# Five groups of narrow float32 products placed side by side in parts of the matrix engine's array

**Profile.** The page is one execution under the profiler, slowest core; times in us unless marked ns, Lnnn a source line. Parts: engine busy times, 40 slices in busy tenths (PEclk is TensorE's granted clock), DMA queues, the critical chain, the costliest instruction groups (busy, mean ns, idle before and its releaser), DMA issues.

```text
span 2717.5 us, 26882 instructions
## 1 busy us (share of the span) xinstructions
PE 2486.2 (91%) x10689; PEld 1408.1 (52%) x10689; DVE 958.0 (35%) x1629; ACT 450.6 (17%) x858; POOL 49.3 (2%) x63
## 2 busy tenths in 40 slices
PE   9999999999999999999999999988889998665656
PEld 4546754464548864558876654433335765221213
DVE  5452454555561454552235642111123242000002
ACT  1101311011111221112223420000002131000001
POOL 0000000000000000011000100000000000000000
PEclk9999999999999999999999999999999999888788
DMA  7458663663459564567422279999997328999998
GB/s 281 144 212 277 222 234 137 227 234 126 170 206 300 176 216 140 216 183 158 145 90 76 103 270 407 421 422 422 422 422 257 109 93 343 421 421 422 422 421 350
DMA packets 239078, 700.95 MB, mean 258 GB/s; under 512 B 16952, under 2 KB 126696, under 8 KB 192296
## 3 DMA queue, kind: packets, MB, share of 16 engines
q1 hardware_dynamic: 231776, 686.73, 66.8%
q10 hardware_dynamic: 5088, 8.33, 0.9%
q0 software_dynamic: 2112, 4.46, 0.9%
HBM read 695.30 MB, written 4.06 MB: 257 GB/s over the span
## 4 chain that ended last, share of the span: by engine, by line
PE 75%; DMA 20%; DVE 2%; SPq 1%; issue 1%; ACT 0%; ACTq 0%; POOL 0%; DVEq 0%
PE bank L589 73%; DMA ring<-moe_w 19%; PE bank L598 2%; SPq L3682 1%; DMA ring<-ada_w 0%; ACT AR L3013 0%; DVE AR L1904 0%; DMA AR<-vec 0%; DVE AR L1901 0%; DVE AR L2506 0%; DVE AR L2780 0%; DVE H L1904 0%; DVE AR L2888 0%; DVE AR L2779 0%; DVE XC L1907 0%
## 5 line engine op out<-in xcount | busy, mean ns | idle before, releaser
L589 PE MATMUL bank<-ring,AR 128*32 128x512 f32 (+3 forms) x3656 | 895.9, 665 | 195.8 <-DMA ring<-moe_w 188.6
L589 PEld LDWEIGHTS bank<-ring,AR 128*32 128x32 f32 (+2 forms) x3656 | 329.1, 150 | 716.5 <-issue 685.1
L589 PE MATMUL bank<-H,ring 128*128 128x256 f32 (+3 forms) x2288 | 513.6, 386 | 1.8 <-DVE H L1904 0.8
L589 PEld LDWEIGHTS bank<-H,ring 128*128 128x128 f32 (+2 forms) x2288 | 423.5, 188 | 85.4 <-issue 25.8
L3013 ACT ACTIVATE AR<-bank 128x512 f32<-128x512 f32 (+3 forms) x306 | 174.9, 576 | 1681.8 <-PE bank L589 1108.2
L589 PE MATMUL bank<-AR 128*128 128x512 f32 (+15 forms) x1456 | 402.9, 446 | 15.0 <-DVE AR L2871 6.2
L589 PE MATMUL bank<-ring,H 128*128 128x256 f32 (+3 forms) x1536 | 407.1, 500 | 1.1 <-DVE H L1904 0.6
L1901 DVE TENSOR_TENSOR AR<-AR,bank 128x512 f32<-128x512 f32 (+2 forms) x156 | 97.1, 624 | 763.5 <-PE bank L589 762.3
L589 PEld LDWEIGHTS bank<-ring,H 128*128 128x128 f32 (+1 forms) x1536 | 228.2, 170 | 153.8 <-issue 115.9
L589 PEld LDWEIGHTS bank<-AR 128*128 128x128 f32 (+7 forms) x1456 | 208.8, 184 | 161.7 <-issue 133.6
L1901 DVE TENSOR_TENSOR SX<-ring 128x1024 f32<-128x1024 f32 (+3 forms) x48 | 78.0, 1624 | 287.5 <-PE bank L589 263.6
(11 more groups left out here) (145 smaller groups left out, 938.1 us busy)
## 6 DMA issues: line engine op xcount, KB each, us to landing
ring<-moe_w SPq DMA_DIRECT2D x364, 1024.0 KB, 15.2
ring<-ffn_w SPq DMA_DIRECT2D x104, 1024.0 KB, 9.5
ring<-ada_w SPq DMA_DIRECT2D x48, 1024.0 KB, 5.5
ring<-m_w_in SPq DMA_DIRECT2D x26, 1024.0 KB, 11.9
ring<-ffn_w SPq DMA_DIRECT2D x32, 768.0 KB, 7.6
ring<-even_w_in SPq DMA_DIRECT2D x24, 1024.0 KB, 6.4
AR<-moe_w SPq DMA_DIRECT2D x18, 512.0 KB, 7.6
ring<-m_w_out SPq DMA_DIRECT2D x8, 1024.0 KB, 11.5
```

The source lines that it names most:

```text
L589: ins = pe.matmul(o, lhsT, rhs, start=start, stop=stop, skip_group_check=True)
```

**Starting point.**

| | us |
|---|---|
| median of 3 runs | 2720.47 |
| lowest to highest | 2719.14 to 2724.95 |
| span of the profiled execution | 2717.5 |
| TensorE busy | 2486.2 (91%) |
| VectorE busy | 958.0 (35%) |
| ScalarE busy | 450.6 (17%) |
| chain that ended last, through PE | 75% |
| chain that ended last, through DMA | 20% |

**Reference program.**

```python
# block 1, first mixer: the low-rank gate input (rank 16) and its up-projection
z = h @ w_in                                             # (256, 1024) @ (1024, 2576)
q, k, v, g, lr, xr, xg = jnp.split(z, MIX0_SPLITS, axis=-1)
log_f = jax.nn.log_sigmoid((lr @ gla_gate_up + gla_gate_bias).astype(jnp.float32)) / GLA_GATE_TEMP

# block 2, even layer, neighbourhood attention: the bias of a window
col_bias = rpb[:, :, col_idx - cols[:, None] + (NA_WIN_COLS - 1)]

# block 2, odd layer: rotary key (32 wide), latent keys (64 of 128 per head), retention scores
cq, ckv, kr, rq, rk, rv, rg = split_cols(h @ w_in, widths)
...
kvh = (rms_norm(ckv_, kv_norm) @ w_ukv).reshape(n + (MLA_HEADS, MLA_NOPE_DIM + MLA_V_DIM))
...
k_rope_all = jnp.concatenate([apply_axial_rope(kr, ang_r, ang_c), krc], axis=1)
...
inner = jnp.einsum('bhij,bhjv->bhiv', jnp.einsum('bhid,bhjd->bhij', qb, kb) * decay_in, vb)
```

**Change tried.** The gate input and the rotary key are sums over eight chunks of 128 features. After the change, four chunks go to four groups of 32 columns of the array, and each group holds its own partial sum in 32 partitions of the bank. For the gate input, the partial sums are added by the up-projection itself, whose weights are loaded four times into 128 partitions with zeros between; for the rotary key, an added product with a selector matrix adds them. The bias rows have 32 rows of depth: the one-hot table is spread over four row groups by four loads, the bias table is copied to three more row groups, and four products are issued to four banks in turn. The latent keys of an odd head go to columns 64 to 127, and two heads are issued in turn. The retention scores of heads 2 and 3 use rows 0 to 63 and 64 to 127 and are issued in turn, ahead of the output of head 1. The evictions follow in place and order.

```diff
--- before.py
+++ after.py
@@ -357,7 +357,7 @@
 
         SHIFT = area(19316, KT)
         CTXIN = area(12288, 2, D)
-        HOT = area(14336, GRID * GRID)
+        HOT = area(14336, GRID * GRID // 4)
         NB = area(8192, GRID * GRID)
         RPBT = area(18432, 56)
 
@@ -976,16 +976,23 @@
                 norm_sum("mix0", S)
                 modulation(5, 6)
                 first = H_AT["mix0"] - 8
-                features("lr", [0], S, cols=16, first=first)
+                w = flat(chunk(KT, 16))
+                b = fill("lr", 0)
+                for k in range(KT):
+                    pe.wait_ge(h_ready, first + k + 1)
+                    r, m = 32 * (k % 4), 32 if k < KT - 1 else 16
+                    mm(bank[b][r:r + m, 0:S], w[:, 16 * k:16 * k + m], H[:, k, 0:S], k < 4, k >= KT - 4,
+                       full[b] if k == KT - 1 else None)
+                done_with_chunk()
                 features("k0", [1], S)
                 features("q0", [2], S)
                 tokens("v0a", [3], 2)
                 tokens("v0b", [4], 2)
                 emptied(pe, "lr")
-                pe.wait_ge(small_in, 16 * 5)
+                pe.wait_ge(small_in, 16 * 8)
                 b = fill("gate", 5)
                 for j in range(2):
-                    mm(bank[b][:, j * S:(j + 1) * S], GUP[0:16, j * P:(j + 1) * P], LR[0:16, :],
+                    mm(bank[b][:, j * S:(j + 1) * S], GUP[:, j * P:(j + 1) * P], LR,
                        j == 0, True, full[b] if j == 1 else None)
                 features("xr0", [6], S)
                 features("xr1", [7], S)
@@ -1162,10 +1169,12 @@
 
                 def bias_rows(n):
 
-                    b = fill(f"hot{n}", 4 + n % 3)
+                    bs = [fill(f"hot{2 * r + n}", 4 + r) for r in range(4)]
                     for j in range(2):
-                        mm(bank[b][0:56, j * S:(j + 1) * S], RPBT[0:32, :], HOT[0:32, n * 512 + j * S:n * 512 + (j + 1) * S],
-                           j == 0, True, full[b] if j == 1 else None)
+                        for r, b in enumerate(bs):
+                            mm(bank[b][0:56, j * S:(j + 1) * S], RPBT[32 * r:32 * r + 32, :],
+                               HOT[32 * r:32 * r + 32, n * 512 + j * S:n * 512 + (j + 1) * S],
+                               j == 0, True, full[b] if j == 1 else None)
 
                 def operands(kind, h, c):
 
@@ -1336,11 +1345,10 @@
                         if c == 1:
                             late_sum("between", 7)
                         if c == 2:
-                            pe.wait_ge(hot_in, 16 * 9)
-                        if c in (2, 3, 5, 6):
-                            n = (2, 3, 5, 6).index(c)
-                            bias_rows(2 * n)
-                            bias_rows(2 * n + 1)
+                            pe.wait_ge(hot_in, 16 * 12)
+                            pe.wait_ge(sig("bias_copies"), 3)
+                        if c in (2, 5):
+                            bias_rows(c // 5)
                         if c == 4:
                             late_sum("even", 7)
                     for name in IN_CHUNKS[0:6]:
@@ -1381,12 +1389,16 @@
                     for k in range(KT):
                         pe.wait_ge(h_ready, H_AT["odd"] - KT + k + 1)
                         mm(bank[b][:, :], w[:, k, 0:P], H[:, k, :], k == 0, k == KT - 1, full[b] if k == KT - 1 else None)
-                    b = fill("kr", 2)
+                    b = fill("kr4", 2)
                     for k in range(KT):
-                        mm(bank[b][64:96, :], w[:, k, P:P + 32], H[:, k, :], k == 0, k == KT - 1,
+                        r = 32 * (k % 4)
+                        mm(bank[b][r:r + 32, :], w[:, k, P:P + 32], H[:, k, :], k < 4, k >= 4,
                            full[b] if k == KT - 1 else None)
                     done_with_chunk()
                     features("rq", [3], S)
+                    emptied(pe, "kr4")
+                    b = fill("kr", 2)
+                    mm(bank[b][64:96, :], const("sel4"), KR, True, True, full[b])
                     features("rk.", [4, 5], 2 * S)
                     tokens("rv0.", [6, 7], 4)
 
@@ -1425,11 +1437,13 @@
                     features("rg0", [7], S)
                     features("rg1", [0], S)
                     w = chunk(1, D)[:, 0, :].rearrange("p (h a) -> p h a", a=P)
-                    for h in range(8):
-                        b = fill(f"kn.{h}", (h + 1) % 8)
+                    for pair in range(4):
+                        heads = [(h, fill(f"kn.{h}", (h + 1) % 8)) for h in (2 * pair, 2 * pair + 1)]
                         for j in range(2):
-                            mm(bank[b][0:64, j * S:(j + 1) * S], w[:, h, 0:64], CKV[:, j * S:(j + 1) * S], j == 0, True,
-                               full[b] if j == 1 else None)
+                            for h, b in heads:
+                                r = 64 * (h % 2)
+                                mm(bank[b][r:r + 64, j * S:(j + 1) * S], w[:, h, 0:64], CKV[:, j * S:(j + 1) * S], j == 0, True,
+                                   full[b] if j == 1 else None)
                     for t in range(4):
                         b = fill(f"vm{t}", 4 + t)
                         for j in range(2):
@@ -1442,14 +1456,15 @@
                     for n in range(4):
                         emptied(pe, f"qr{n}")
                     idle_products(0)
-                    def ret_scores(h):
-                        r, j = 64 * (h % 2), h // 2
+                    def ret_scores(*heads):
                         for n in range(2):
-                            b = fill(f"rs{h}.{n}", 2 * (h % 2) + n)
+                            bs = [(h, fill(f"rs{h}.{n}", 2 * (h % 2) + n)) for h in heads]
                             for i in range(2):
                                 kt = 2 * n + i
-                                mm(bank[b][:, i * S:(i + 1) * S], RK[r:r + 64, j, kt * P:(kt + 1) * P], RQ[r:r + 64, j, :],
-                                   i == 0, True, full[b] if i == 1 else None)
+                                for h, b in bs:
+                                    r, j = 64 * (h % 2), h // 2
+                                    mm(bank[b][:, i * S:(i + 1) * S], RK[r:r + 64, j, kt * P:(kt + 1) * P], RQ[r:r + 64, j, :],
+                                       i == 0, True, full[b] if i == 1 else None)
 
                     def ret_output(h):
                         emptied(pe, f"rs{h}.0")
@@ -1482,9 +1497,8 @@
 
                     attention("mla", first_scores)
                     ret_output(0)
-                    ret_scores(2)
+                    ret_scores(2, 3)
                     ret_output(1)
-                    ret_scores(3)
                     ret_output(2)
                     ret_output(3)
                     emptied(pe, "mla.o5")
@@ -2297,7 +2311,7 @@
                 step(min0_minus(LC[:, 0:4], lam, LC[:, 8:12]))
                 step(ts(LC[:, 0:4], LC[:, 0:4], 8.0, ALU.mult))
                 ts(LC[:, 4:8], LC[:, 0:4], -1.0, ALU.mult).then_inc(sig("lam_ready"), 1)
-                take("lr", LR[0:16, :], lambda b: b[0:16, 0:S])
+                take("lr", LR, lambda b: b[:, 0:S])
                 take("k0", K0)
                 b = filled(dve, "gate")
                 ts(Z0[:, 0, :], bank[b][:, 0:S], column("gla_gate_bias", 0), ALU.add)
@@ -3401,7 +3415,7 @@
                     def bias_rows(n):
                         take(f"hot{n}", NB[0:56, n * 512:(n + 1) * 512], view=lambda b: b[0:56, :])
 
-                    for n in range(4):
+                    for n in range(0, 8, 2):
                         bias_rows(n)
                     projection("vd0", 1)
                     root("even")
@@ -3409,7 +3423,7 @@
                     f(LAM[:, 0:2], LAM[:, 0:2], ACT.Exp).then_inc(sig("lam_exp"), 1)
                     add_shift(0, 0, (0,), 0)
                     projection("vd1", 1)
-                    for n in range(4, 8):
+                    for n in range(1, 8, 2):
                         bias_rows(n)
                     projection("qn0", 1)
                     projection("qn1", 1)
@@ -3484,8 +3498,9 @@
 
                     load_decay(0)
                     load_decay(1)
+                    take("kr4", KR, view=lambda b: b[:, :])
+                    take("rq", RQ)
                     take("kr", KR[64:96, :], view=lambda b: b[64:96, :])
-                    take("rq", RQ)
                     emptied(act, "cq")
                     f(CSQ[:, 0:512], flat(CQ), ACT.Square).then_inc(sig("csq"), 1)
                     emptied(act, "ckv")
@@ -3508,7 +3523,7 @@
                         take(f"rg{n}", RG[:, 2 * n:2 * n + 2, :], ACT.Silu)
                     logs()
                     for h in range(1, 8, 2):
-                        take(f"kn.{h}", KM[0:64, h, :], view=lambda b: b[0:64, :])
+                        take(f"kn.{h}", KM[0:64, h, :], view=lambda b: b[64:128, :])
                     for t in range(4):
```

(16 more changed lines are left out.)

**Effect.** New time over old: 0.9936, so faster.

The kernel with the change takes 2703.99 us (median of five runs, 2702.83 to 2704.99) against 2720.47 us before (five runs, 2719.14 to 2724.95). The ratio is 0.9936, with a 95% interval from 0.9926 to 0.9947: 16.5 us less, and the five runs of either kernel lie clear of each other. The table ahead of the change counts the first three runs of the kernel before; two more gave the same median. The span of the profiled execution went from 2717.5 to 2701.0 us.

What follows compares the result with a forecast made beforehand. The matrix engine was taken as the limit where all five groups run, with only the expert stages waiting for weights. Five savings sum to 17 us, less 1.5 us for new waits: 2705 us predicted, range 2700 to 2713.

Steps and rivals of the forecast that it cites:

- gate input: Gate input products on the matrix engine: 16 x 0.222 = 3.6 us become about 1.2, 2.4 us saved.
- rotary key: Rotary key products: 7.1 us become 16 x 0.113 = 1.8, plus 0.9 for the selector product, 4.4 us saved.
- bias rows: Bias rows: four stretches of 1.93 us, 7.7 in all, become about 2.5, 5.2 us saved.
- latent keys: Latent key products: 7.1 us become 32 x 0.126 = 4.0, 3.1 us saved.
- allowance for new waits: 1.5 us taken off the summed savings; likeliest wait at the first bias rows, behind four table loads and three copies.
- retention scores, heads 2 and 3: Retention scores of heads 2 and 3: two stretches of 1.99 us become one of about 2.0, 2.0 us saved.
- wait for the evicted partial sums of the rotary key: Before the added selector product: this wait should be hidden behind the retention queries; no size given.
- the expert stages pass the lead on: Expert stages: their weight stream begins when ring slots come free, so an earlier end upstream moves it by the same amount.
- The strongest way to no gain: First bias rows: loads queue, PE waits 10 us or more, moved evictions take back the rest, giving 2719 us.

**Why the prediction was right, and where its allowance for waits was not.**

The forecast was 2705 us, with 2700 to 2713 as the range; the kernel took 2704.0. It was a sum of five shortened stretches on TensorE, less an allowance for new waits.

**The main cause.** Products that use a part of the array now run at the same time as others in the rest of it, and each of the five stretches lies on a path where TensorE is the limit. The time fell by 16.5 us. In the profiled executions the changed kernel gets ahead of the kernel before at just these stretches: by 2.0 us at the gate input, 5.7 at the bias rows (5.5 of it their products), 4.0 at the rotary key, 3.4 at the latent keys, 2.1 at the retention scores. Elsewhere the lead grew by 0.3 us ahead of the bias rows and fell by 1.1 in the first expert stage. With the two heads of a pair put into the same columns, but everything else as in the change, the latent keys took 7.12 us again instead of 3.67, and the kernel 2707.3 us in one run. This control exists for the latent keys alone. Undoing the bias rows cost 5.6 us, and the odd layer's three groups by themselves saved 9.3; that leaves 1.6 us for the gate input, which was not undone by itself.

**Alone and side by side.** The forecast took the price of packed products from groups that the kernel before already packed: 0.113 us per instruction at four to the array and 512 columns, 0.126 us at two and 256. Each term against what was measured:

| group | forecast saving us | measured in the traces us | stretch before and after |
|---|---|---|---|
| rotary key | 4.4 | 4.0 | 7.1; 1.9, and 1.0 for the selector product |
| latent keys | 3.1 | 3.4 | 7.12; 3.67 |
| retention scores, heads 2 and 3 | 2.0 | 2.1 | 11.41; 9.30 with the products around them |
| bias rows | 5.2 | 5.5 | 7.7; 2.2 |
| gate input | 2.4 | 2.0 | by the lead |

No term is off by more than 0.4 us. Two were too high and three too low, and that their sum came out at 17.0, as forecast, is in part luck. The forecast also held that the wait for the evicted partial sums of the rotary key would be hidden behind the retention queries; it was, as the selector product starts at 2084.78 us without a wait. The Trainium skill, "TensorEngine Tiling (Array Packing)", section Overview, gives a speedup of up to 2 times for a dimension of at most 64 and up to 4 times for one of at most 32. This case agrees and comes close to it: 7.12 / 3.67 = 1.94 for the latent keys, 7.7 / 2.2 = 3.5 for the bias rows, 7.1 / 1.9 = 3.7 for the rotary key without the selector product.

**That the expert stages pass the lead on.** The forecast said that the stages that wait for weights begin their stream when slots of the ring come free, and so move forward as a whole. That held. At the mixer's end the changed kernel's products lead by 16.45 us, and a load of expert weights is issued 16.45 us earlier (2217.71 against 2234.16). With the bias rows alone put back, the kernel came 6.87 us later to the first expert stage and 6.84 us later to the odd layer behind it; 1.33 us of that is a wait for the table load in that execution, and in the medians it took 5.6 us more. With only the odd layer's three groups changed, it took 9.3 us less than before, where the three groups are worth 9.56 in its trace.

**The allowance of 1.5 us for new waits was too large, and its reason did not hold.** The five measured savings are 17.0 us and the time fell by 16.5, so 0.5 us would have done; most of the distance from the forecast 2705 us to the measured 2704.0 is this term. It was taken off above all for the first bias rows, where four table loads and three copies have to end before TensorE can start. In the profiled execution that wait was hidden: the last copy ended at 1257.14 us and the products started at 1257.23. The margin is nearly nothing, but it was no larger before the change, when the one load landed at 1259.3 us and the products started at 1259.43. Two runs with the old single load waited 1.14 and 1.33 us for it; of three with the new loads, one waited 1.52 us and two did not wait.

What was lost in the profiled execution instead was 1.5 us in the first expert stage, where 32 products that the change doesn't touch took 5.57 us at a granted clock of 0.50 instead of 4.04 at 1.00; gains of up to 0.4 us elsewhere made up for most of it. Three kernels that are the same up to that point, the changed one among them, took 5.57, 5.57 and 4.04 us there, so the change doesn't always bring the loss. Whether it makes it likelier is open: two kernels without any change ahead of that point took 4.04, and one with only the gate input changed ahead of that point took 5.50. The like stretch behind the odd layer took 5.56 us in the kernel before too.

**The strongest way to no gain,** in which the loads queue behind the small loads of the bias table for 10 us or more, did not come. GpSimd issued the four loads in 2.03 us from 1244.21 on, directly behind the bias table's, and the copies could begin 10.1 us after the last issue; the longest wait of TensorE there in any trace was 1.52 us.

**What to carry to other kernels.**

Where a row of products uses at most half of the array's rows or columns and TensorE is the limit there, put their operands or outputs at other partition offsets; the saving can be read ahead from a group that the kernel already packs, as the price per instruction times the count, and here it reached the end through stages that wait for weights, since their stream starts when slots come free. It is the place in the array that counts: for the latent keys the same issue in turn in the same columns saved nothing, and head by head in different columns saved as much. Where packing needs extra loads or copies, look at how close they land to the first use. A wait of 1.14 us there cost 4.5 us in all in the one run where the clock fell behind it, and waits of 1.33 and 1.52 us cost only their own length in two others.

**What the runs showed of the hardware that was not expected.**

- Products in a free half of the columns did not wait for earlier ones in the busy half, even with four instructions of 256 columns issued ahead of them: with the two heads of a pair in different halves but issued one head after the other, the latent keys took 3.72 us for 32 instructions, against 3.67 in turn and 7.12 in one half. Two instructions start 0.013 us apart at the beginning of that stretch, where those of one half start 0.22 us apart. The Trainium skill, "TensorE: Matmul & The Clock Gate", section Part 3: Packing small matmuls — row/col tiling, says that matmuls start and end strictly in the order of the program. By a rule like that, the second head's first instruction could start only with the first head's last, and three quarters of the time in one half would be left, about 5.4 us; the measurement differs from it here, and it decides. How the engine comes to this, and how far ahead it can reach, was not tried, nor was it tried for rows.
- Short waits of TensorE were sometimes followed by half the clock. In the run with only the odd layer's groups changed, after 1.14 us of waiting for the table load, the granted clock was 0.50 from 1263.5 to 1267 us, and the next 32 products took 10.01 us instead of 7.17; after waits of 1.33 and 1.52 us at the same place in two other kernels it stayed at 1.00. At the first expert stage, behind a wait of 1.27 and one of 1.09 us close together, it fell in three of six traces, and at the second, behind 0.62 and 0.89 us, in four of six. The activity ahead doesn't tell the two apart: in the 4 us before the first expert stage's 32 products TensorE was busy for 1.75 us in the kernel before, where the clock stayed, and for 1.74 in the changed kernel, where it fell. Three of the kernels are the same up to that place and differ there all the same. What decides between the two stays open.
